# A mixture-of-experts work list: seven of its eight items written out straight, the eighth and any extra ones left in a loop

**Trace summary.** How to read it: one execution, slowest core, us unless ns; L and a number is a source line. 1 busy time by engine, 2 the same in 40 slices (tenths; PEclk the granted TensorE clock), 3 DMA queues, 4 the chain that set the end, 5 groups by cost and what they waited for, 6 DMA issues and landing times.

```text
span 1746.2 us, 29376 instructions
## 1 busy us (share of the span) xinstructions
PE 1610.1 (92%) x12316; PEld 824.1 (47%) x12316; DVE 426.2 (24%) x864; ACT 322.9 (18%) x562; POOL 88.4 (5%) x147
## 2 busy tenths in 40 slices
PE   5999899999989989879999999999999999999993
PEld 3647679999855757633333233333233232333331
DVE  2223444543334631331111111111111111111113
ACT  1102324333201321110111111110201111111102
POOL 2001100001021100000000000000000000000001
PEclk9999799999989998879999999999999999999997
DMA  9804524354731218249999999999999999999962
GB/s 265 315 0 67 85 97 145 122 141 123 233 98 36 61 53 325 100 150 388 394 348 394 390 346 394 350 387 394 350 389 391 334 395 390 346 394 350 380 254 90
DMA packets 216838, 448.18 MB, mean 257 GB/s; under 512 B 11013, under 2 KB 45386, under 8 KB 216714
## 3 DMA queue, kind: packets, MB, share of 16 engines
q1 hardware_dynamic: 207450, 425.82, 67.2%
q0 software_dynamic: 7984, 19.91, 4.6%
q10 hardware_dynamic: 1280, 0.54, 0.2%
HBM read 436.01 MB, written 10.22 MB: 256 GB/s over the span
## 4 chain that ended last, share of the span: by engine, by line
PE 90%; DVE 4%; issue 3%; DMA 2%; ACT 1%; SPq 0%; POOL 0%; POOLq 0%; ACTq 0%; DVEq 0%
PE bank L918 34%; PE bank L921 11%; PE bank L432 10%; PE wide L921 6%; PE bank L436 4%; PE bank L437 4%; PE bank L438 4%; PE bank L615 2%; PE bank L872 2%; PE wide L951 2%; PE bank L753 1%; PE wide L445 1%; PE bank L471 1%; DMA arena<-in_g_q 1%; PE bank L771 1%
## 5 line engine op out<-in xcount | busy, mean ns | idle before, releaser
L918 PE MATMUL bank<-mring,arena 128*32 128x512 f32 x4032 | 650.1, 603 | 29.0 <-issue 27.6
L919 PE MATMUL bank<-mring,arena 128*32 128x512 f32 x1344 | 644.8, 603 | 0.0
L918 PEld LDWEIGHTS bank<-mring,arena 128*32 128x32 f32 x4032 | 164.8, 111 | 405.0 <-issue 398.0
L921 PE MATMUL bank<-mring,arena 128*32 128x512 f32 x1792 | 238.8, 602 | 0.0
L1710 ACT ACTIVATE arena<-bank 64x512 f32<-64x512 f32 x56 | 33.3, 594 | 748.6 <-PE bank L921 748.6
L436 PE MATMUL bank<-ffparts,wpart 128*128 128x288 f32 (+1 forms) x528 | 159.1, 301 | 4.7 <-DVE ffparts L991 4.2
L437 PE MATMUL bank<-ffparts,wpart 128*128 128x288 f32 (+1 forms) x528 | 156.3, 296 | 0.0
L438 PE MATMUL bank<-ffparts,wpart 128*128 128x288 f32 (+1 forms) x528 | 155.8, 295 | 0.0
L919 PEld LDWEIGHTS bank<-mring,arena 128*32 128x32 f32 x1344 | 143.4, 111 | 0.0
L1455 DVE TENSOR_TENSOR arena<-arena,bank 64x512 f32<-64x512 f32 x56 | 38.1, 680 | 403.6 <-ACT arena L1712 403.6
L921 PEld LDWEIGHTS bank<-mring,arena 128*32 128x32 f32 x1792 | 61.5, 112 | 137.2 <-issue 137.2
(11 more groups left out here) (358 smaller groups left out, 1353.2 us busy)
## 6 DMA issues: line engine op xcount, KB each, us to landing
mring<-in_w_gate_m SPq DMA_DIRECT2D x112, 1024.0 KB, 8.2
mring<-in_w_up_m SPq DMA_DIRECT2D x112, 1024.0 KB, 9.9
mring<-in_w_down_m SPq DMA_DIRECT2D x112, 1024.0 KB, 8.7
ring<-in_w_in_a SPq DMA_DIRECT2D x6, 2048.0 KB, 23.8
ring<-in_w_down_d SPq DMA_DIRECT2D x8, 1344.0 KB, 7.0
ring<-in_w_gate_d SPq DMA_DIRECT2D x5, 2048.0 KB, 7.8
ring<-in_w_up_d SPq DMA_DIRECT2D x5, 2048.0 KB, 8.0
ring<-in_cache_ckv SPq DMA_DIRECT2D x40, 128.0 KB, 2.1
```

What stands on the lines that cost most here:

```text
L918: pe.matmul(oX[strip(q), :], x[:, c, strip(q)], wA[c], start=(first and c == 0), stop=(last and c == 1))
L919: pe.matmul(oX[strip(3), :], x[:, c, strip(2)], wB[c], start=(first and c == 0), stop=(last and c == 1))
L921: ins = pe.matmul(oY[strip(q), :], x[:, q // 2, strip(q % 2)], wB[q // 2], start=first, stop=last)
```

**Starting point.**

- three runs, median (lowest to highest): 1745.91 us (1744.72 to 1750.67)
- the profiled execution, its own time: 1747.79 us
- its span, first to last instruction: 1746.2 us
- TensorE matmul busy, share of the span: 92%
- mean granted TensorE clock: 0.955
- DMA, mean over the span: 256 GB/s of HBM traffic

**Computes.**

```python
def moe_swiglu(x, g_norm, w_router, w_gate, w_up, w_down):
    """Per-token top-2-of-8 routing; softmax over the two selected logits."""
    xn = rms_norm(x, g_norm)
    logits = (xn @ w_router).astype(jnp.float32)
    top_v, top_i = lax.top_k(logits, TOP_K)
    ...
    for e in range(N_EXPERTS):
        he = jax.nn.silu(xn @ w_gate[e]) * (xn @ w_up[e])
        y = y + gate[..., e:e + 1] * (he @ w_down[e])
```

**Modification.** On TensorE, VectorE, ScalarE and GpSimd the body of the loop becomes a function `item(it)`. It is called from Python for `it` = 0 to 6 (on GpSimd 2 to 8), which writes the body out seven times with constants; then come the wait for `tables_ready` and the `value_load` of the number of items, and a loop `Fori(E - 1, n_items)` over what is left: item 7 and the extras. On SyncE the loop of fixed bound becomes a Python `for`. Nothing else changes; the order of the work on each engine stays, but for the `value_load`s, which stood ahead of the first item and stand ahead of the eighth now.

```diff
--- before.py
+++ after.py
@@ -926,10 +926,7 @@
             pe.wait_ge(S["idx_made"], 1)
             pe.wait_ge(S["xgt_full"], 16)
             tokens()
-            pe.wait_ge(S["tables_ready"], 1)
-            n_items = pe.value_load(ints[0:1, 0:1], min_val=E, max_val=ITEMS)
-
-            with pe.Fori(0, n_items) as it:
+            def item(it):
                 def weights(step, chunks_):
                     h = ORDER.index(step)
                     pe.wait_ge(*loaded(it, h))
@@ -976,6 +973,13 @@
                 pe.wait_ge(S["xgt_full"], it * 16 + 32)
                 tokens()
                 down(CE - 1)
+
+            for it in range(0, E - 1):
+                item(it)
+            pe.wait_ge(S["tables_ready"], 1)
+            n_items = pe.value_load(ints[0:1, 0:1], min_val=E, max_val=ITEMS)
+            with pe.Fori(E - 1, n_items) as it:
+                item(it)
 
 
         @block.vector
@@ -1419,9 +1423,6 @@
             link(v.tensor_tensor(posI[:, :, E:E + EXTRA], posI[:, :, E:E + EXTRA], kb.unsqueeze(1).to_broadcast([P, 3, EXTRA]),
                                  ALU.subtract))
 
-            v.wait_ge(S["tables_ready"], 1)
-            n_items = v.value_load(ints[0:1, 0:1], min_val=E, max_val=ITEMS)
-
             def take_tokens(count):
                 v.wait_ge(S["tok_full"], count)
                 for half in range(2):
@@ -1448,7 +1449,7 @@
                 link(v.reduce_sum(rowf[:, k, :], rsel, AX.X))
             link(v.tensor_scalar(outrow[:, :, :], rowf, 0.0, None, ALU.max))
 
-            with v.Fori(0, n_items) as it:
+            def item(it):
                 def hidden(j):
                     u = ub[j % 2]
                     v.wait_ge(S["silu_done"], it * CE + j + 1)
@@ -1471,6 +1472,13 @@
                 take_tokens(it + 2)
                 v.wait_ge(S["y_hi"], it + 1)
                 v.tensor_tensor(ybuf[0:64, CW:D], ybuf[0:64, CW:D], bank[5][0:64, :], ALU.add).then_inc(S["y_free"], 1)
+
+            for it in range(0, E - 1):
+                item(it)
+            v.wait_ge(S["tables_ready"], 1)
+            n_items = v.value_load(ints[0:1, 0:1], min_val=E, max_val=ITEMS)
+            with v.Fori(E - 1, n_items) as it:
+                item(it)
             for t0, tn, tt in TOK:
                 v.wait_ge(out_full[tt], 32)
                 for k in range(2):
@@ -1702,9 +1710,7 @@
             a.activation(gk[:, :, 1:2], gk[:, :, 1:2], ACT.Exp).then_inc(S["gk_exp"], 1)
 
             a.wait_ge(S["kv_stored"], 64)
-            a.wait_ge(S["tables_ready"], 1)
-            n_items = a.value_load(ints[0:1, 0:1], min_val=E, max_val=ITEMS)
-            with a.Fori(0, n_items) as it:
+            def item(it):
                 def open_gate(j):
                     a.wait_ge(S["used"], it * IH + consumed(GATED[j]))
                     a.activation(ub[j % 2][0:64, :], bank[2 + j % 2][64:P, :], ACT.Copy)
@@ -1718,6 +1724,13 @@
                 a.activation(ybuf[0:64, CW:D], bank[5][64:P, :], ACT.Copy)
                 a.activation(ybuf[64:TCAP, CW:D], bank[4][TCAP:P, :], ACT.Copy)
                 a.activation(ybuf[0:TCAP, 0:CW], bank[4][0:TCAP, :], ACT.Copy).then_inc(S["y_hi"], 1)
+
+            for it in range(0, E - 1):
+                item(it)
+            a.wait_ge(S["tables_ready"], 1)
+            n_items = a.value_load(ints[0:1, 0:1], min_val=E, max_val=ITEMS)
+            with a.Fori(E - 1, n_items) as it:
+                item(it)
             for t0, tn, tt in TOK:
                 a.wait_ge(S["acc_ready"], tt + 1)
                 s = cols[0:tn, 8 + tt:9 + tt]
@@ -1795,12 +1808,17 @@
                 g.wait_ge(S["gd_free"], GD_MOE + 2 * tt + 2)
                 g.dma_start(xs[t0:t0 + tn, :], xtk[0:tn, tt, :]).then_inc(S["xs_stored"], 16)
             fetch_tokens(1)
-            g.wait_ge(S["tables_ready"], 1)
-            n_items = g.value_load(ints[0:1, 0:1], min_val=E, max_val=ITEMS)
-            with g.Fori(2, n_items + 2) as it:
+            def item(it):
                 fetch_tokens(it)
                 g.wait_ge(S["y_free"], it)
                 g.dma_start(ys[bass.ds(it * TCAP - 2 * TCAP, TCAP), :], ybuf[0:TCAP, :]).then_inc(S["y_stored"], 16)
+
+            for it in range(2, E + 1):
+                item(it)
+            g.wait_ge(S["tables_ready"], 1)
+            n_items = g.value_load(ints[0:1, 0:1], min_val=E, max_val=ITEMS)
+            with g.Fori(E + 1, n_items + 2) as it:
+                item(it)
             g.wait_ge(S["y_stored"], n_items * 16 + 16 * EXTRA)
             g.tensor_tensor(cols[32:33, 15:16], c("one", 1), c("one", 1), ALU.add)
             g.wait_ge(S["xs_stored"], 48)
@@ -1887,7 +1905,7 @@
                 if 10 <= h < 13:
                     sp.wait_ge(*release[CH["wo0"]])
                 expert_half(0, h)
-            with sp.Fori(0, E - 1) as it:
+            for it in range(E - 1):
                 item_rest(it, it)
                 item_first(it, it + 1)
             item_rest(E - 1, E - 1)
```

**Predicted.** TensorE, busy 92% of the span, was taken to bound the kernel, with loop jumps as its waits. 42.1 us less 1.0 gives 41.1; 1745.91 - 41.1 gives 1705 us, range 1700 to 1712.

**Effect.** The kernel now needs 2.4% less time.

The changed kernel took 1704.46 us, median of four runs (1701.45 to 1707.29), beside 1745.51 us (1744.72 to 1750.67) for the kernel before: a ratio of 0.9758 with a 95% interval of 0.9732 to 0.9784, or 41.1 us less. The profiled execution was the fastest of the four, 1701.45 us.

A forecast was written before the change was run, and what follows sets the result against it.

The forecast's parts named there:

- Six jumps and the low clock behind them: TensorE between items: idle time 28.9 us and low clock 13.2 us, together 42.1 us over all seven boundaries.
- Boundary 7: TensorE ahead of item 7: waits for tables, loads the item count, enters the loop; charged 1.0 us, bounds 0 to 5.8.
- The rows of the old entry: Profile rows at the old loop's entry: VectorE 0.99 us, ScalarE 1.0 us, TensorE 0.34 us; basis for charging 1.0 us.
- the lower bound: Load ahead of item 7 costs nothing if it runs while queued matmuls are still executing.
- Rival A: Entry into the remaining loop costs as much as a jump back, 5.8 us instead of 1.0: 1709.6 us; chance 0.11.
- The other engines and the table loads: Other engines' loads ahead of item 7 covered; ScalarE's repeated 1.28 us table loads saved but not waited for: counted nothing.
- Constants in the place of registers: Waits and addresses: within an item no round waits for registers, so worth nothing.
- The transfers: Weight loads: 45.16 MB per item in 114.0 us needs 396 GB/s; each load has 25 us in hand; charged nothing.
- the shortfall of 1%: If transfers fell short of 396 GB/s by 1%, they would lose 1.1 us per item, some 8 us over seven.
- Rival B: Transfers become the bound, deciding below 384 GB/s: 1721 to 1746 us; chance 0.03.
- Rival C: Straight code's own pages, 56 in seven items, arrive late; at 1 us each 1761 us, slower; chance 0.02.
- Rival D: Something else at the item's end, not the jump, takes the 4 us and stays: 1746 us; chance 0.03.

The follow-up runs named there:

- e1: Changed kernel with only TensorE written out straight, VectorE, ScalarE, GpSimd and SyncE looping as before: 1706.78 us, ratio 0.977.
- e2: Changed kernel with TensorE keeping its loop over all items and the four other engines straight: 1745.17 us, ratio 0.999.
- e5: Changed kernel plus the wait for the tables and the load of the number of items on TensorE ahead of items 1 to 6: 1703.12 us.
- e11: Changed kernel with the second half of the gate and up products of every piece left out, all loads kept: 1683.38 us.
- e12: The changed kernel unaltered, run again on the same chip beside the version with four added products: 1702.67 us.

**Why the prediction was right.**

The forecast, 1705 us, was 0.5 us off the median, by the mechanism that it named. That it came as near as this is luck, since the runs of the changed kernel are 5.8 us apart. By its steps:

- *Six jumps and the low clock behind them.* The seven boundaries were put at 42.1 us. From the point where item 1 could have started to the last matmul's end it is 840.2 us before (1716.87 - 876.65) and 798.3 after (1671.28 - 873.01): 41.9 us. e1 and e2 show that all of it was TensorE's own jump.
- *Boundary 7* was mis-sized: charged 1.0 us, measured 0 (0.86 us for two rounds, as at any other boundary). The rows of the old entry priced the load on engines that had nothing queued; on TensorE it runs under the queued matmuls, the lower bound that the prediction gave. e5 shows it. Rival A falls with it.
- *The other engines and the table loads* at nothing: e1 keeps them all and is as fast. Of the eight pairs of table loads in the mixture a single load is left, where two or three pairs were expected. The reason given for the jumps was partly wrong: the prediction had the other engines' jumps covered, and in the trace of before they hardly cost anything (ScalarE's and VectorE's 0.07 us or less).
- *Constants in the place of registers* at nothing: 0.3 us at the first item's start, where TensorE computed the values for its waits between the last token copy and the first matmul (idle for 1.40 us in the earlier trace rows, 1.1 us now). The prediction read this as part of the entry with its load; the trace has the load done 1.7 us earlier.
- *The transfers* at nothing, with the shortfall of 1%, "some 8 us over seven, still inside the 25": the verdict held and the shortfall was larger. The least time between a landing and its use fell by 11 us over the list, to 10. The windows were to carry 390 to 397 GB/s throughout and carried 388 late in the list. Rival B was near in its mechanism and far in its effect: with the transfers as the bound (e11) they carry 392 GB/s, and it would have decided below 384. The 358 GB/s for loads from HBM that the Trainium skill's page "DMA: Bandwidth & Descriptors" gives in the section "Where 436 GB/s comes from" is not what held here: e11 carries 392.
- *Rival C*, late pages: no wait within an item or between two; the added straight code is fetched with fewer packets, not more (97 and 19 on the profile's two instruction queues, 109 and 15 before). *Rival D*: the wait went with the jump.
- What hides in the agreement: the two profiled executions differ by 46.3 us, more than the medians. 2.4 of it lie ahead of the mixture's first matmul (at 757.60 instead of 760.03 us), where the code is the same but for the loads of the number of items and the waits' values (the 0.3 us above), 1.2 in item 0, whose low clock ended sooner, and 0.7 behind the list's last matmul. e12, the same kernel again, starts the mixture at 762.91 us and has the longer low clock. So most of this is scatter, no more than what runs of one kernel differ by.

**What to carry to other kernels.**

On TensorE a jump back over a body of some ten packets of code took 6 us, of which queued matmuls hid 2.6; a jump over a few instructions took 0.2. On an engine that is always busy, look for equal "issue" waits, one fewer than the passes, read the duration of the loop's branch, and price the low clock that follows them as well. Write the passes that always run straight and leave a loop for the rest; on this kernel it was enough to do so on the one engine on the path. Before counting such a gain in full, compare the transfers' rate at the new pace with the best that the trace shows over a long stretch, and what is missing, over all passes, with the depth of the ring.

**What was not expected of the hardware.**

Six equal idle times of TensorE, 2.63 us each, were followed by the low clock at every second boundary and not at the others, where 1.9 us never and 3.7 us and more always were. A load of a register from SBUF on TensorE, 0.49 us long, cost nothing ahead of an item. And a short loop of three passes between two streams of matmuls cost nothing either, while one branch back over a whole item took some 6 us.
